# Ada sums over two feed-forward parts, row sums in blocks that rows follow, norm rows loaded behind the last of them, and 512-column passes in the projections

## What was changed

It has these parts:

- `wide_cols` takes the place of `col` in the blocks 1 to 10 of both feed-forward parts and 3 to 15 of the MLP. `x_hi` and `x_lo` are now the halves of one tile `x_both`, and one matmul of 512 columns (256 of hi, 256 of lo) takes the place of two; the product with the weights' lo is a second one of 256 columns. A chunk now fills two PSUM banks, the sum over hi in the first 256 columns of each, that over lo in the others. The gate has banks 4 and 5 in each block, up has 6 and 7.
- ScalarE therefore copies the second halves (`low_part`), VectorE adds the first halves to them, and Silu, ReLU with square, and the product work on the sums. ScalarE and VectorE do `split(g + 3)` ahead of the gate's evacuation, and in block 10 `split(g + 4)` too.
- The Ada steps are spread: 16 in ffn0 (blocks 1 to 7: 2, 2, 2, 3, 2, 2, 3), 8 in ffn1 (blocks 1 to 6). The rows 0 to 3 are summed in ffn0 after up in blocks 5, 6, 8 and 10, rows 4 and 5 in ffn1 in blocks 8 and 10.
- A row is first split in hi and lo (`mod_high`, `mod_low` into `mod_part`, which shares memory with `lnrow`), and four f32r matmuls add it up. They use banks 4 and 5, after this block's Silu.
- The first four rows go to a DRAM tensor `mods` before the odd layer, and GpSimd loads them back, spread to all partitions, ahead of ffn1's Ada loads. `gained` of the first two rows moves to block 9 of ffn1.
- `ln_rows` for the norms ln1 and ln3 is issued after the last row sum of the part (`mod_sum`) in the place of the end of the norm before.
- Several semaphores are merged under new names (`cleared`, `rope_cos`, `a_silu_c`), with the same waits.

```diff
@@ tiles
-        x_hi = sb("x_hi", [P, KT, S], F32R)
-        x_lo = sb("x_lo", [P, KT, S], F32R)
+        x_both = sb("x_both", [P, 2, KT, S], F32R)
+        x_hi, x_lo = x_both[:, 0, :, :], x_both[:, 1, :, :]
...
-        ADA_BLOCKS = range(1, 10)
-        MOD_AT = {4: 0, 5: 1, 7: 2, 8: 3, 10: 4}
-        MOD_LAST = 5
+        ADA_STEPS = {"ffn0": (0, 2 * KT), "ffn1": (2 * KT, ADA_N)}
+        ADA_BLOCKS = {"ffn0": 7, "ffn1": 6}
+        MOD_AT = {"ffn0": {5: 0, 6: 1, 8: 2, 10: 3}, "ffn1": {8: 4, 10: 5}}
@@ gpsimd
+            def ada_loads(m0, m1):
+
+                pool.memset(modrow[:, m0:m1, :], 0.0).then_inc(sem("ada_zero"), 1)
+                pool.wait_ge(sem("ada_zero"), 1 + (m0 > 0))
+                pool.dma_start(modrow[0:1, m0:m1, :].rearrange("p m d -> p (m d)"), A["ada_b_2"][0:1, m0 * D:m1 * D])\
+                    .then_inc(sem("ada_bias"), 16)
+                if m0:
+                    pool.wait_ge(sem("mods_moved"), 16)
+                    pool.dma_start(modrow[:, 0:4, :].rearrange("p m d -> p (m d)"), mods[0:1, :].to_broadcast([P, 4 * D]))\
+                        .then_inc(sem("mods_moved"), 16)
+                for n in range(m0 * KT // 2, m1 * KT // 2):
...
             pool.wait_ge(*sig_at("ln0", "x", 4))
+            ada_loads(0, 4)
+            pool.wait_ge(sem("mod_sum"), 4)
             ln_rows("ln1")
+            pool.wait_ge(sem("mod_row"), 4)
+            pool.dma_start(mods[0:1, :], modrow[0:1, 0:4, :].rearrange("p m d -> p (m d)")).then_inc(sem("mods_moved"), 16)
@@ tensor
+            def wide_cols(c, bank, between=None):
+
+                pe.wait_ge(lo_split, c + 1)
+                for m in range(2):
+                    if between and m:
+                        between()
+                    cols = slice(m * P, (m + 1) * P)
+                    for k in range(KT):
+                        wh, wl = slot("hi", c)[:, k, cols], slot("lo", c)[:, k, cols]
+                        pe.matmul(PS[:, bank + m, :], wh, x_both[:, :, k, :], start=k == 0, stop=False, skip_group_check=True)
+                        last = pe.matmul(PS[:, bank + m, 0:S], wl, x_hi[:, k, :], start=False, stop=k == KT - 1,
+                                         skip_group_check=True)
+                last.then_inc(chunk_used, 1)
...
             def mod_sums(m, bank):
 
-                pe.wait_ge(sem("ada_fma"), KT * (m // 2 + 1))
+                pe.wait_ge(sem("mod_low"), m + 1)
                 for n in range(2):
-                    last = pe.matmul(PS[:, bank + n, :], ones[:, :], modrow[:, m, n * HB:(n + 1) * HB], start=True, stop=True)
+                    for part in range(2):
+                        last = pe.matmul(PS[:, bank + n, :], ones_r[:, :], mod_part[:, part, n * HB:(n + 1) * HB],
+                                         start=part == 0, stop=part == 1, skip_group_check=True)
...
                 for i in range(1, NF):
-                    b = 6 - 2 * (i % 2)
-                    pe.wait_ge(hid_done, o + i)
-                    if name == "ffn1" and i - 1 in MOD_AT:
-                        pe.wait_ge(sem("mod_row"), MOD_AT[i - 1] + 1)
-                    col(at[name, "g", i], b, x_hi, x_lo)
+                    if i == 1:
+                        pe.wait_ge(hid_done, o + 1)
+                    else:
+                        pe.wait_ge(sem("ffn_silu"), o + i + 1)
+                    if i - 1 in MOD_AT[name]:
+                        pe.wait_ge(sem("mod_row"), MOD_AT[name][i - 1] + 1)
+                    wide_cols(at[name, "g", i], 4)
...
-                    col(at[name, "g", i] + 1, b + 1, x_hi, x_lo)
-                    if name == "ffn1" and i in MOD_AT:
+                    if i > 1:
                         pe.wait_ge(hid_done, o + i + 1)
-                        mod_sums(MOD_AT[i], 6 - 2 * ((i - 1) % 2))
+                    wide_cols(at[name, "g", i] + 1, 6)
+                    if i in MOD_AT[name]:
+                        pe.wait_ge(sem("ffn_silu"), o + i + 2)
+                        mod_sums(MOD_AT[name][i], 4)
@@ scalar, a feed-forward block
                     split(g + 2)
+                    split(g + 3 + (i == NF - 1))
+                    if i in MOD_AT[name]:
+                        mod_high(MOD_AT[name][i])
+                    n = (NF - 1) * (name == "ffn1") + i
                     act.wait_ge(chunk_used, g + 1)
                     if i >= 2:
                         act.wait_ge(hid_done, o + i)
-                    act.activation(gate_s[:, i % 2, :, :], bank2(6 - 2 * (i % 2)), ACT.Silu).then_inc(silu, 1)
-                    split(g + 3)
+                    act.activation(gate_s[:, i % 2, :, :], PS[:, 4:6, S:2 * S], ACT.Copy).then_inc(sem("low_part"), 1)
+                    act.wait_ge(sem("gate_sum"), n)
+                    act.activation(gate_s[:, i % 2, :, :], gate_s[:, i % 2, :, :], ACT.Silu).then_inc(silu, 1)
+                    act.wait_ge(chunk_used, g + 2)
+                    act.activation(b_sb[:, i % 2, :, :], PS[:, 6:8, S:2 * S], ACT.Copy).then_inc(sem("low_part"), 1)
@@ vector, a feed-forward block
-                        split(g + 3)
+                        split(g + 3 + (i == NF - 1))
+                        if i in MOD_AT[name]:
+                            mod_low(MOD_AT[name][i])
+                        n = (NF - 1) * (name == "ffn1") + i
+                        dve.wait_ge(sem("low_part"), 2 * n - 1)
+                        dve.tensor_tensor(gate_s[:, i % 2, :, :], PS[:, 4:6, 0:S], gate_s[:, i % 2, :, :], ALU.add)\
+                           .then_inc(sem("gate_sum"), 1)
+                        dve.wait_ge(sem("low_part"), 2 * n)
+                        link(dve.tensor_tensor(hid[:, i % 2, :, :], PS[:, 6:8, 0:S], b_sb[:, i % 2, :, :], ALU.add))
                         dve.wait_ge(silu, o + i + 2)
-                        dve.wait_ge(chunk_used, g + 2)
-                        dve.tensor_tensor(hid[:, i % 2, :, :], gate_s[:, i % 2, :, :], bank2(7 - 2 * (i % 2)), ALU.mult)\
+                        dve.tensor_tensor(hid[:, i % 2, :, :], gate_s[:, i % 2, :, :], hid[:, i % 2, :, :], ALU.mult)\
                            .then_inc(hid_done, 1)
                     if ada:
                         ada_step(dve, ada.pop(0))
...
-                    if name == "ffn1" and i == NF - 1:
+                    if name == "ffn1" and i == NF - 2:
                         gained(1, 0, 1.0)
                         gained(2, 1, 0.0)
@@ the MLP: tensor, scalar, vector
-                pe.wait_ge(sem("mlp_relu"), i - 3 + 4)
-                col(at["mlp", "m", i], 4 + i % 3, x_hi, x_lo, between=opening_turns if i == 3 else None)
+                pe.wait_ge(sem("mlp_relu"), max(i + 2, 6) if i > 3 else 2)
+                if i == 4:
+                    pe.wait_ge(sem("mlp_lo"), 3)
+                wide_cols(at["mlp", "m", i], 6 - 2 * (i % 2), between=opening_turns if i == 3 else None)
...
-                act.activation(relu_s[:, i % 3, :, :], bank2(4 + i % 3), ACT.Relu).then_inc(sem("mlp_relu"), 1)
+                b = 6 - 2 * (i % 2)
+                act.activation(relu_s[:, i % 3, :, :], PS[:, b:b + 2, S:2 * S], ACT.Copy).then_inc(sem("low_part"), 1)
...
+                dve.tensor_tensor(relu_s[:, i % 3, :, :], PS[:, b:b + 2, 0:S], relu_s[:, i % 3, :, :], ALU.add)\
+                   .then_inc(sem("mlp_relu"), 1)
```

More of the change, by code:

```diff
@@ L89, in build @@
         x_tok = sb("x_tok", [P, 2, D])
-        x_hi = sb("x_hi", [P, KT, S], F32R)
-        x_lo = sb("x_lo", [P, KT, S], F32R)
+        x_both = sb("x_both", [P, 2, KT, S], F32R)
+        x_hi, x_lo = x_both[:, 0, :, :], x_both[:, 1, :, :]
         r_all = sb("r", [P, 2 * D])
         sq_all = sb("sq", [P, 2 * D + 8])
-        lnrow = sb("lnrow", [P, 2, D])
+        with ExitStack() as row_views:
+            lnrow = sb("lnrow", [P, 2, D], F32, row_views)
+        mod_part = sb("mod_part", [P, 2, D], F32R)
         const = sb("const", [P, CONST_W])
@@ L97, in build @@
         ones = sb("ones", [P, P])
+        ones_r = sb("ones_r", [P, P], F32R)
         d_skip = sb("d_skip_sb", [P, KT])
@@ L534, in _ @@
                                    cos.rearrange("p (o s) -> p o s", o=1).to_broadcast([32, 2, S]), ALU.mult)\
[L535 removed]
+                    .then_inc(sem("rope_cos"), 1)
             pool.wait_ge(sem("kr_sum"), 1)
             pool.tensor_copy(km[rr, :, :], kr_rot[rr, :].rearrange("p (o s) -> p o s", o=1)
[L539 removed]
+                             .to_broadcast([32, MLA_H, S])).then_inc(sem("rope_cos"), 1)
             pool.wait_ge(*sig_at("ln2", "x", 4))
[L542 to L551 removed]
+            ada_loads(4, 6)
             pool.wait_ge(sem("ada_fma"), ADA_N)
@@ L554, in _ @@
             gain_row(1)
+            pool.wait_ge(sem("mod_sum"), 6)
+            ln_rows("ln3")
             pool.wait_ge(*sig_at("ln3", "x", 4))
@@ L893, in _ @@
             base = first["odd"]
+            pe.wait_ge(sem("mod_row"), 4)
             for h in range(2):
@@ L1041, in _ @@
             ffn("ffn1", "ln2", "pre", r_tok)
```

(42 more changed lines are left out.)

55 lines of the change are left out of this document (25 added, 30 removed).

## What the kernel has to compute

```python
def swiglu(x, w_gate, w_up, w_down):            # 1024 -> 2816 -> 1024, twice (ffn0, ffn1)
    return (jax.nn.silu(x @ w_gate) * (x @ w_up)) @ w_down
def squared_relu_mlp(h, w_in, w_out):           # 1024 -> 4096 -> 1024
    return jnp.square(jax.nn.relu(h @ w_in)) @ w_out
def modulate(h, shift, scale):
    return h * (1 + scale) + shift
# second_block:
mod_lat = jnp.split(jax.nn.silu(c) @ ada_w + ada_b, 6)      # ada_w is 1024 x 6144
a = modulate(rmsnorm(h, g_pre), mod_lat[0], mod_lat[1])
h = h + mod_lat[2] * rmsnorm(short_gated_conv(a, ...), g_post)
f = squared_relu_mlp(modulate(rmsnorm(h, g_pre_ff), mod_lat[3], mod_lat[4]), w_in, w_out)
h = h + mod_lat[5] * rmsnorm(f, g_post_ff)
```

## Where the time went without the edit

| | |
|---|---|
| median of 3 runs | 981.01 us (980.94 to 981.77) |
| the profiled execution | 980.15 us, span 978.3 us |
| mean granted TensorE clock | 0.997 of full speed |
| busy: PE, DVE, ACT, POOL | 944.3, 645.9, 466.6, 62.0 us |
| ffn0: first gate chunk of block 1 to the norm's first addition | 158.5 to 327.8 us |
| ffn1: the same | 501.9 to 680.1 us |

### One profiled run, no edit

The page is one execution under the profiler, slowest core; times in us unless marked ns, Lnnn a source line. Parts: engine busy times, 40 slices in busy tenths (PEclk is TensorE's granted clock), DMA queues, the critical chain, the costliest instruction groups (busy, mean ns, idle before and its releaser), DMA issues.

```text
span 978.3 us, 15123 instructions
## 1 busy us (share of the span) xinstructions
PE 944.3 (97%) x6537; PEld 862.8 (88%) x6537; DVE 645.9 (66%) x737; ACT 466.6 (48%) x577; POOL 62.0 (6%) x79
## 2 busy tenths in 40 slices
PE   6999989999999999999899999999899999999997
PEld 6999879999999799876699989998799989999986
DVE  4976896645454863676659788788866865555554
ACT  6556744434343465755544343445344644444442
POOL 2034000000000000220030001000000000000000
PEclk9999999999999999999999999999999999999999
DMA  9744466565565453412579999995566456566531
GB/s 280 239 131 130 136 205 219 186 195 178 181 203 177 130 173 110 133 44 87 176 283 331 381 317 338 308 348 165 185 198 198 130 175 213 175 194 191 174 128 44
DMA packets 122282, 190.52 MB, mean 195 GB/s; under 512 B 6566, under 2 KB 103080, under 8 KB 119144
## 3 DMA queue, kind: packets, MB, share of 16 engines
q1 hardware_dynamic: 115184, 156.94, 49.5%
q0 software_dynamic: 5616, 31.78, 8.8%
q10 hardware_dynamic: 1416, 0.83, 0.3%
HBM read 188.49 MB, written 1.05 MB: 194 GB/s over the span
## 4 chain that ended last, share of the span: by engine, by line
PE 80%; DVE 10%; ACT 5%; issue 3%; DMA 1%; DVEq 0%; POOL 0%; ACTq 0%
PE PS L565 15%; PE PS L567 15%; PE PS L566 15%; PE PS L572 10%; PE PS L574 9%; PE PS L573 9%; DVE lo L1575 3%; ACT hi L1136 2%; PE PS L699 1%; PE PS L663 1%; DMA raw<-even_w_in 1%; DVE r L1645 1%; ACT hid L1437 1%; DMA sq<-norm_gains 1%; ACT sq L1321 1%
## 5 line engine op out<-in xcount | busy, mean ns | idle before, releaser
L1575 DVE TENSOR_TENSOR lo<-raw,hi 128x2048 fp32r<-128x2048 f32 (+2 forms) x150 | 336.1, 2258 | 168.8 <-ACT hi L1136 168.6
L565 PE MATMUL PS<-x_hi,hi 128*128 128x256 f32 x1320 | 374.4, 284 | 1.9 <-DVE x_lo L1772 1.9
L567 PE MATMUL PS<-x_hi,lo 128*128 128x256 f32 x1320 | 372.3, 282 | 0.0
L566 PE MATMUL PS<-x_lo,hi 128*128 128x256 f32 x1320 | 371.7, 282 | 0.0
L1136 ACT ACTIVATE hi<-raw 128x2048 fp32r<-128x2048 f32 (+2 forms) x150 | 278.1, 1880 | 10.2 <-DMA raw<-even_w_in 8.0
L565 PEld LDWEIGHTS PS<-x_hi,hi 128*128 128x128 f32 x1320 | 251.2, 190 | 4.3 <-DVE lo L1575 2.3
L566 PEld LDWEIGHTS PS<-x_lo,hi 128*128 128x128 f32 x1320 | 251.2, 190 | 1.9 <-issue 0.5
L567 PEld LDWEIGHTS PS<-x_hi,lo 128*128 128x128 f32 x1320 | 251.2, 190 | 0.0
L572 PE MATMUL PS<-hi,hid_hi 128*128 128x512 f32 x352 | 141.2, 401 | 1.1 <-DVE lo L1575 0.7
L574 PE MATMUL PS<-hi,hid_lo 128*128 128x512 f32 x352 | 138.6, 394 | 0.0
L573 PE MATMUL PS<-lo,hid_hi 128*128 128x512 f32 x352 | 138.5, 393 | 0.0
(11 more groups left out here) (280 smaller groups left out, 825.5 us busy)
## 6 DMA issues: line engine op xcount, KB each, us to landing
raw<-ffn_w_gate SPq DMA_DIRECT2D x22, 1024.0 KB, 5.4
raw<-ffn_w_up SPq DMA_DIRECT2D x22, 1024.0 KB, 5.5
raw<-ffn_w_down SPq DMA_DIRECT2D x22, 1024.0 KB, 5.0
raw<-mlp_w_in SPq DMA_DIRECT2D x16, 1024.0 KB, 5.6
raw<-mlp_w_out SPq DMA_DIRECT2D x16, 1024.0 KB, 5.0
sq<-ada_w POOLq DMA_DIRECT2D x12, 1024.0 KB, 6.3
r<-ada_w POOLq DMA_DIRECT2D x12, 1024.0 KB, 7.2
raw<-sc_w_in SPq DMA_DIRECT2D x12, 1024.0 KB, 5.3
```

Of the source, the lines that this page charges most:

```text
L565: pe.matmul(dst, wh, hi, start=start, stop=False, skip_group_check=True)
L566: pe.matmul(dst, wh, lo, start=False, stop=False, skip_group_check=True)
L567: return pe.matmul(dst, wl, hi, start=False, stop=stop_, skip_group_check=True)
L1575: dve.tensor_tensor(split_view("lo", c), split_view("raw", c), split_view("hi", c).bitcast(F32), ALU.subtract)\
```

## A guess before measuring

TensorE, busy 97% of the span, was taken as the bound. ffn0 +9.9, ffn1 -5.5, short convolution -1.7, MLP -1.5 gave +1.2, with the clock +5.2: 986.2 us on the median, range 978 to 992.

## Timing with the edit

Run time stayed within half a per cent, up by 0.40%.

The changed kernel takes 984.6 us (median of 21 runs, 980.54 to 994.26) against 981.13 us (21 runs, 979.03 to 983.08): a ratio of 1.0040, 95% interval 1.0027 to 1.0053. It is slower, by about 3.5 us, where 986.2 was forecast. The execution profiled took 983.52 us, span 981.7 us, mean granted clock 0.992 of full speed.

A forecast was written before the change was run, and what follows sets the result against it.

The forecast's parts named there:

- Passes: Feed-forward and MLP blocks: a 512 and a 256 pass for three of 256 save 0.0072 us per step, 6.1 us in all.
- Rows in parts: Modulation row sums: four f32r passes of 512 columns take 0.92 us a row, where fp32 matmuls took 1.72.
- Waits: TensorE waits for Silu before row sums: 3.5, 3.5, 2.4 us in ffn0 blocks 5, 8, 10; 4.7 in ffn1 block 10.
- the third Ada step's load: ffn0 blocks 5 and 8: load lands 6.8 us after issue, at 11.1, so that step ends at 13.4.
- Exits: Ends of ffn0 and ffn1: last up to transposes takes 17.4 us (+2.4) and 22.65 us (+2.8).
- ffn0 as a whole: First feed-forward part: passes, three rows, waits and exit sum to +9.9 us, before the clock.
- Clock: Falls to 1.2 GHz after the waits of 3.5, 3.5 and 4.7 us cost 1.5, 1.5 and 1.0: 4.0 us.
- that the clock holds: Rival: the clock stays up through the waits, giving 982.2 us; chance 0.15.
- The memory trip: Rival: 2 MB broadcast at ffn1's entry delays weights, 5.5 us of transfers, 991.7 us; chance 0.15.
- The faster case: Rival: VectorE is not late and Silu is there when up ends, so no waits: 968.1 us; chance 0.08.

The follow-up runs named there:

- run 8: Changed kernel with each Ada step working on 64 of its 2048 columns, the rest of the product left out: 977.2 us, ratio 0.9962.
- (5): Changed kernel with VectorE alone taking mod_low and the gate's sum ahead of its remainder of chunk g+3: 978.45 us, ratio 0.9979.
- (4): Changed kernel with the two gains of ffn1 computed in block 7 instead of 9: 981.15 us, ratio 1.0001.
- run 7: Changed kernel with row sums by fp32 matmuls in the new places, without high and low part: 982.6 us, ratio 1.0008.
- run 6: Changed kernel with VectorE's gate sum ahead of its remainder, first two row sums behind blocks 6 and 7, ffn1 gains in block 7: 977.53 us, ratio 0.9949.

## Looking back

### Why the prediction was right, point by point

- **Passes**: right in kind, somewhat small. A pair saves (11.35 + 11.50 - 11.19 - 11.10) / 2 = 0.28 us, 0.0088 for each of its 32 steps, where 0.0072 was taken: 7.4 us for 848. Three passes again cost 4.1 us, and 5.6 with the waits that they shorten, so between 5.6 and 7.4. The fixed 2.5 ns of the Trainium skill (TensorE: Matmul & The Clock Gate, "Back-to-back issue gap") would give 2.1 us as an estimate; the trace shows more.
- **Rows in parts**: as forecast. Four matmuls took 1.03 us in block 8 (295.86 to 296.89, until the next start), 0.92 forecast, and 1.87 at the lower clock in block 5.
- **Waits**: right in place and cause, and short by some 0.9 us each in blocks 5 and 8. They were 2.60, 2.41, 2.64 and 4.71 us; forecast 3.5, 3.5, 2.4, 4.7. The term that was mis-sized is the third Ada step's load: VectorE waited 0.53 us for it, not the 1.7 that a landing of 6.8 us gives. The loads took 5.1 to 13.7 us, in the median 5.7, and the value taken was the median of a busier stretch. None came in block 6 or in block 8 of ffn1, as said. The experiments show each part of the chain: Ada steps (8), the remainders (5), the gains (4), the row's high and low part (7).
- **Exits**: right up to the norm's first addition, 337.05 - 327.30 = 9.75 us behind the row sum's Silu (forecast 9.85), and short behind it. From the end of the last up to the first transposes it took 19.0 us in ffn0 (forecast 17.4) and 24.5 in ffn1 (forecast 22.65, and 1.0 of clock). What failed is which engine sets the exit: the prediction had VectorE's chain end last in ffn0 (17.4) and TensorE just inside it (17.2), with no fall of the clock behind the 2.4 us wait. The fall came, TensorE's down rows took 15.35 us (328.38 to 343.73) where 13.85 was forecast, and the transposes started at once behind them.
- **ffn0 as a whole**: +10.7 us to its transposes, where +9.9 and two falls of 1.5 made +12.9. This nearness is partly luck, since errors cancel: the waits were 2.0 us shorter, the fall behind block 8 (1.5) didn't come and the passes won some 0.5 more, and against that stands the exit with 1.6 more. ffn1: 7.2 - 10.7 = -3.5, forecast -5.5 + 1.0 = -4.5. All behind it: 3.4 - 7.2 = -3.8, forecast -3.2.
- **Clock**: a share of the right size in the wrong places. Falls came behind blocks 5 and 10 of ffn0 and behind block 10 of ffn1; a fall was forecast for block 8 and none for the 2.6 us wait of block 10. The price of 1.5 us each is about right where no wait follows: from the row sum to the next gate chunk it took 8.19 us behind block 5 (239.73 to 247.92) and 6.49 behind block 8 (295.86 to 302.35), 1.7 less. But the fall at 133 us from which the price was read cost nothing in the end. The profile of run 8 has that fall and that of run 6 has not, and both take 31.3 us from the wait before it (126.87 and 126.91) to block 1 of ffn0 (158.19 and 158.22): behind the slow matmuls a wait for VectorE is shorter by as much. The granted clock in the runs: the 4 runs of the changed kernel below 982 us had a mean clock of 0.995 to 0.997, the 5 above 988 us 0.989 to 0.992.
- **Rivals**: that the clock holds (982.2) is what run 7 comes near to, for another kernel. The memory trip delays no weights: ScalarE, which takes the raw chunks first, waits 9.6 us in all before its first parts, 7.5 of it for raw weights of the even layer (before: 10.2 and 8.0), and the odd layer up to ffn1 is as long as it was (168.8 and 168.9 us). The faster case, 968.1 with no waits, needed VectorE not to be late. Runs 5 and 6 took the waits ahead of the row sums away by other means, and reached 978.45 and 977.5 only: the sum for that rival took the waits as lost time, but a part of those of block 10 is VectorE's own time, due again at the exit.

### What to carry to other kernels

Price a moved operation by what stands behind it on its engine at that moment, and follow the engine on to the next place where another waits for it: 10.8 us of waits taken away here gave 6.15 us of time, since 4.3 us came back at the exits. Before you put a small operation ahead of a large one on one engine, look at whose result the large one uses: the same reordering won 6 us on one engine and lost 8 on two. And a saving in streaming is worth less in a block that ends in a wait: 1.5 of 5.6 us went into longer waits here. Before you explain a difference of a few us between two profiles by the edit, compare them ahead of the first line that the edit touches.
